# A hybrid decoder layer on one core: the last expert item put on its tokens by a product, GpSimd adding two row tiles, the router on residual rows, loads ahead of the last row store, value products first

## What was changed

- Tail: the last item is no longer scattered. `match` (128 x 512) holds in rows 0 to 95 a one where the column's token is the slot's token, and in rows 96 to 127 the transposed gate table; `ys_bias` holds in rows 0 to 95 the last item's scaled rows and in rows 96 to 127 `b_down`. One product of the two gives bias and last item together, in eight banks. The left half of the rows is scaled by ScalarE, the right by VectorE. `sum_rows` is read back after the scatter of the item before. VectorE adds tiles 0 and 1 of it ahead of the products, GpSimd tiles 2 and 3. The load of `g_final` and the table load for the square root stand earlier.
- Router: TensorE transposes the residual rows `res` instead of the normed ones; the gain `g_ffn` is multiplied into the router weight (it comes in with the small vectors, transposed), and one over the root into the logits. For the last row tile ScalarE does the norm behind the copies for the router, scales the rows, and GpSimd multiplies them with the gain.
- SP: the last row tile is stored behind the four weight loads; `b_down` is loaded after the output products.
- TensorE: products of ones with ones (`warm`), which nobody reads, at five places of the router and routing.
- VectorE: the split of the first item's rows stands inside the chain of tables; the copy `e_no` stands earlier.
- Attention: the value products stand ahead of the log-weights, and GpSimd masks an item one step earlier, ahead of its sum.

The diff, cut to its core (indentation reduced):

```diff
+VECS = 32 + KD
...
-dense = view(ring, at, NT, E); at += NT * E
-b_down_sb = view(ring, at, D, rows=E); at += D
-gates_T = view(ring, LATE_AT + KEYS * E, NT, P, rows=E)
-assert KEYS * E + NT * P <= D + KD * E
+dense = view(ring, at, NT, E)
...
+dense_wide = [view(ring, at + (i + 1) * E - P, P) for i in range(NT)]; at += NT * E
+assert KEYS * E + P <= D + KD * E
+token_no = view(ring, at, T); at += T
...
+match = view(ring, at, T); at += T
+assert SLOTS + E == P
...
-vec_rows = view(ring, ROWS_AT + 3 * D, P, rows=32)
+vec_rows = view(ring, ROWS_AT + 3 * D, P, rows=VECS)
...
+ys_bias = view(misc, at, D)
...
-vecT = sb("vecT", [P, 32])
-G_MIX, G_ATT, G_CONV, CONV_W, CONV_B = 0, 8, 12, 16, 28
+vecT = sb("vecT", [P, VECS])
+G_MIX, G_ATT, G_CONV, CONV_W, CONV_B, G_FFN = 0, 8, 12, 16, 28, 32
...
+LAST_BANKS = (0, 1, 2, 3, 6, 7, 4, 5)
...
-    for src, at_, n in ((g_mix[0], G_MIX, 8), (g_attn_out[0], G_ATT, 4), (g_conv_out[0], G_CONV, 4), (conv_b[0], CONV_B, 4)):
+    for src, at_, n in ((g_mix[0], G_MIX, 8), (g_attn_out[0], G_ATT, 4), (g_conv_out[0], G_CONV, 4), (conv_b[0], CONV_B, 4), (g_ffn[0], G_FFN, KD)):
...
-    sp_.dma_start(b_down_sb, b_down[0]).then_inc(late_in, 16)
...
-    for i in range(NT):
+    def store_row(i):
...
         sp_.wait_ge(row_ready, i + 1)
         sp_.dma_start(ffn_rows[i * P:(i + 1) * P, :], rows2[i % 2]).then_inc(row_stored[i], 16)
+    for i in range(NT - 1):
+        store_row(i)
     sp_.wait_ge(outp, 2 * NT)
+    sp_.dma_start(ys_bias[SLOTS:P, :], b_down[0]).then_inc(bd_in, 16)
     for g in range(6, KD):
         load_gu(0, g)
     for g in range(2):
         load_dn(0, g)
+    store_row(NT - 1)
     sp_.wait_ge(logit_done, NT)
     sp_.wait_ge(xs_in, 16)
...
-    sp_.wait_ge(pair_used, through(full, PAIRS - 1, GU_PAIRS))
+    sp_.wait_ge(pair_used, full * PAIRS + PAIRS)
...
-    sp_.wait_ge(y_out, full * 16 + 48)
+    sp_.wait_ge(y_out, full * 16 + 32)
...
-    pe.wait_ge(vec_in, 5 * 16)
-    pe.transpose(banks[4][:, 0:32], vec_rows[:, :], ident[0:32, 0:32]).then_inc(vec_turned, 1)
+    pe.wait_ge(vec_in, 6 * 16)
+    pe.transpose(banks[4][:, 0:VECS], vec_rows[:, :], ident[0:VECS, 0:VECS]).then_inc(vec_turned, 1)
...
-        if 2 <= s < NI + 2:
-            log_weights(s - 2)
-            log_weights(s - 1)
-        if s + 1 in unit_at:
-            project(unit_at[s + 1])
...
         if s >= 4:
             attend(s - 4)
             attend(s - 3)
+        if 2 <= s < NI + 2:
+            log_weights(s - 2)
+            log_weights(s - 1)
+        if s + 1 in unit_at:
+            project(unit_at[s + 1])
...
     def turn_row_tile(i):
-        pe.wait_ge(row_ready, i + 1)
+        pe.wait_ge(res_added, 2 * (i + 1))
...
-            mm = pe.transpose(banks[4 + c // 4][:, (c % 4) * P:(c % 4 + 1) * P], rows2[i % 2][:, c * P:(c + 1) * P], ident[:, :])
+            mm = pe.transpose(banks[4 + c // 4][:, (c % 4) * P:(c % 4 + 1) * P], res[:, i, c * P:(c + 1) * P], ident[:, :])
...
-            pe.wait_ge(late_in, 64)
+            pe.wait_ge(gain_in, 1)
...
+    def warm(n, at=7):
...
+        for _ in range(n):
+            pe.matmul(banks[at][:, 0:P], ones[:, :], ones[:, :], start=True, stop=True)
...
+    warm(6)
     turn_row_tile(NT - 1)
+    warm(3)
     router(NT - 1)
+    warm(14)
...
+    warm(5)
     sum_ids(0)
+    warm(20, 0)
     pe.wait_ge(idx_copied, 1)
     pe.wait_ge(xs_in, 16)
...
-                mm = pe.transpose(banks[6][0:E, i * P:(i + 1) * P], dense[:, i, :], ident[:, :])
+                mm = pe.transpose(banks[6][:, i * P:(i + 1) * P], dense_wide[i], ident[:, :])
...
+    pe.wait_ge(bd_in, 16)
+    pe.wait_ge(match_ready, 1)
+    pe.wait_ge(last_left, 1)
...
-        if m >= 4:
-            pe.wait_ge(base_ready, m - 3)
-        pe.matmul(banks[m % 4][:, :], gates_T[:, m // 2, :], b_down_sb[:, (m % 2) * 512:(m % 2 + 1) * 512],
+        if m == 1:
+            pe.wait_ge(last_right, 1)
+        pe.matmul(banks[LAST_BANKS[m]][:, :], match[:, (m // 2) * P:(m // 2 + 1) * P], ys_bias[:, (m % 2) * 512:(m % 2 + 1) * 512],
...
-            act.wait_ge(row_turned, i - 1)
-        act.activation(rows2[i % 2], res[:, i, :], ACT.Square, accum_out=ss[:, i:i + 1]).then_inc(row_sq, 1)
-        act.wait_ge(row_sq, i + 1)
-        act.activation(rs[:, i:i + 1], ss[:, i:i + 1], ACT.Ln, scale=1.0 / D, bias=eps_t[:, :]).then_inc(row_var, 1)
-        act.wait_ge(row_var, i + 1)
-        act.activation(rs[:, i:i + 1], rs[:, i:i + 1], ACT.Exp, scale=-0.5).then_inc(row_root, 1)
...
+        def row_norm():
...
+            act.activation(rows2[i % 2], res[:, i, :], ACT.Square, accum_out=ss[:, i:i + 1]).then_inc(row_sq, 1)
+            act.wait_ge(row_sq, i + 1)
+            act.activation(rs[:, i:i + 1], ss[:, i:i + 1], ACT.Ln, scale=1.0 / D, bias=eps_t[:, :]).then_inc(row_var, 1)
+            act.wait_ge(row_var, i + 1)
+            act.activation(rs[:, i:i + 1], rs[:, i:i + 1], ACT.Exp, scale=-0.5).then_inc(row_root, 1)
...
+        if i < NT - 1:
+            row_norm()
...
+        if i == NT - 1:
+            row_norm()
+            act.wait_ge(row_root, NT)
+            act.activation(rows2[i % 2], res[:, i, :], ACT.Copy, scale=rs[:, i:i + 1]).then_inc(row_scaled, 1)
...
-    act.wait_ge(pair_used, through(trip, PAIRS - 1, GU_PAIRS))
+    act.activation(rs[:, NT:NT + 1], eps_t[:, :], ACT.Sqrt)
...
-    act.activation(ys, down_banks, ACT.Copy, scale=slot_gate[:, 0:1]).then_inc(ys_ready, 1)
...
-    act.activation(rs[:, NT:NT + 1], eps_t[:, :], ACT.Sqrt)
+    act.wait_ge(pair_used, through(trip, PAIRS - 1, GU_PAIRS))
+    act.activation(ys[:, 0:512], down_banks[:, 0:512], ACT.Copy, scale=slot_gate[:, 0:1]).then_inc(last_left, 1)
...
-        act.wait_ge(final_sum, i + 1)
+        act.wait_ge(base_ready, 2 * (i + 1))
...
-    v.tensor_copy(vecT[:, :], banks[4][:, 0:32]).then_inc(vec_ready, 1)
+    v.tensor_copy(vecT[:, :], banks[4][:, 0:VECS]).then_inc(vec_ready, 1)
...
-    v.wait_ge(late_in, 64)
+    v.wait_ge(late_in, 48)
+    v.tensor_tensor(w_router_sb, w_router_sb, vecT[:, G_FFN:G_FFN + KD].rearrange("p (a b) -> p a b", b=1).to_broadcast([P, KD, E]), ALU.mult).then_inc(gain_in, 1)
+    e_no = late(E)
+    v.tensor_copy(e_no, slot_no[:, 0:E]).then_inc(gain_in, 1)
...
+        if i >= 1:
+            v.wait_ge(logit_done, i)
+            v.scalar_tensor_tensor(out=logits[:, i - 1, :], in0=banks[6][:, 0:E], scalar=rs[:, i - 1:i], in1=b_router_b,
+                                   op0=ALU.mult, op1=ALU.add).then_inc(route, 1)
+        if i == NT - 1:
+            break
...
-        if i >= 1:
-            v.wait_ge(logit_done, i)
-            v.tensor_tensor(logits[:, i - 1, :], banks[6][:, 0:E], b_router_b, ALU.add).then_inc(route, 1)
+    v.wait_ge(row_root, NT)
...
-    v.tensor_tensor(logits[:, NT - 1, :], banks[6][:, 0:E], b_router_b, ALU.add).then_inc(route, 1)
+    v.scalar_tensor_tensor(out=logits[:, NT - 1, :], in0=banks[6][:, 0:E], scalar=rs[:, NT - 1:NT], in1=b_router_b,
+                           op0=ALU.mult, op1=ALU.add).then_inc(route, 1)
...
+    v.wait_ge(gain_in, 2)
...
-    e_no = late(E)
-    v.wait_ge(slots_ready, 1)
-    step(v.tensor_copy(e_no, slot_no[:, 0:E]))
...
+    def lower_turned(dst, upper_done, n, done):
...
+        v.wait_ge(upper_done, n + 1)
+        upper_part, lower_part = (dst[:, i, :, :].rearrange("p (a b) c -> p a (b c)", b=4) for i in range(2))
+        v.tensor_tensor(lower_part, turn_banks, upper_part.bitcast(F32), ALU.subtract).then_inc(done, 1)
...
+    v.wait_ge(row_ready, NT)
...
+    lower_turned(xsT, xsT_hi, 0, xsT_lo)
...
-    def lower_turned(dst, upper_done, n, done):
...
-        v.wait_ge(upper_done, n + 1)
-        upper_part, lower_part = (dst[:, i, :, :].rearrange("p (a b) c -> p a (b c)", b=4) for i in range(2))
-        v.tensor_tensor(lower_part, turn_banks, upper_part.bitcast(F32), ALU.subtract).then_inc(done, 1)
...
-    lower_turned(xsT, xsT_hi, 0, xsT_lo)
...
-            v.tensor_copy(gates_T, banks[6][0:E, :].rearrange("p (a b) -> p a b", b=P)).then_inc(dense_ready, 1)
+            v.wait_ge(tokens_ready, 2)
+            v.tensor_copy(match[SLOTS:P, :], banks[6][SLOTS:P, :]).then_inc(dense_ready, 1)
...
-    v.wait_ge(y_out, trip * 16 + 32)
-    v.tensor_copy(row_idx[:, :], row_tab[:, bass.ds(trip + 1, 1)]).then_inc(row_moved, 1)
-    for m in range(2 * NT):
-        v.wait_ge(bias_done, m + 1)
-        o = res[:, m // 2, (m % 2) * 512:(m % 2 + 1) * 512]
-        v.tensor_tensor(o, banks[m % 4][:, :], o, ALU.add).then_inc(base_ready, 1)
-    v.wait_ge(base_ready, 2 * NT)
+    v.tensor_copy(slot_g[:, 2:3], row_tab[:, bass.ds(trip + 1, 1)]).then_inc(picked, 1)
+    v.wait_ge(picked, 1)
+    v.tensor_scalar(match[0:SLOTS, :], token_no[0:SLOTS, :], slot_g[:, 2:3], None, ALU.is_equal).then_inc(match_ready, 1)
...
+    for i in range(2):
+        combine(i)
+    v.wait_ge(final_sum, 2)
+    v.wait_ge(y_out, trip * 16 + 32)
+    v.wait_ge(slot_gate_ready, trip + 2)
+    v.wait_ge(pair_used, through(trip, PAIRS - 1, GU_PAIRS))
```

(35 more changed lines are left out.)

## What the kernel has to compute

```python
def reference(x, meta_tokens, g_mix, w_in, ..., g_final):      # x (1, 512, 1024), 16 meta tokens ahead
    h = concat(meta, x)
    n = rms_norm(h, g_mix)
    q, k, v, cb, cc, cx = split(n @ w_in)                       # w_in (1024, 3072)
    att  = stick_breaking_attention(q, k, v)                    # 8 heads of 64, key blocks of 128
    conv = cb * (conv_w3(cc * cx) + conv_b)
    h = h + concat(rms_norm(att, g_attn_out), rms_norm(conv, g_conv_out)) @ w_out
    xf = rms_norm(h, g_ffn)
    logits = xf @ w_router + b_router                           # 32 experts, top 4
    gates = softmax(top_logit)
    hid = clamped_swiglu(xf[rows] @ w_gu[e] + b_gu[e])          # per routed (token, expert)
    h = h + sum(gate * (hid @ w_down[e] + b_down[e]))
    return rms_norm(h, g_final)[:, 16:]
```

## The kernel as it stood

| what | us |
|---|---|
| median of 3 runs (1549.6 to 1553.49) | 1550.62 |
| the profiled execution | 1549.3 |
| its span, first to last instruction | 1547.6 |
| TensorE busy | 1475.5 (95%) |
| VectorE busy | 1228.2 (79%) |
| ScalarE busy | 996.3 (64%) |
| GpSimd busy | 378.9 (24%) |

### Profiler output for the unedited kernel

The page is one execution under the profiler, slowest core; times in us unless marked ns, Lnnn a source line. Parts: engine busy times, 40 slices in busy tenths (PEclk is TensorE's granted clock), DMA queues, the critical chain, the costliest instruction groups (busy, mean ns, idle before and its releaser), DMA issues.

```text
span 1547.6 us, 21067 instructions
## 1 busy us (share of the span) xinstructions
PE 1475.5 (95%) x6887; PEld 1016.1 (66%) x6887; DVE 1228.2 (79%) x1136; ACT 996.3 (64%) x796; POOL 378.9 (24%) x309
## 2 busy tenths in 40 slices
PE   5989989996999999999999999999999999999995
PEld 5866654454666666666766766666666766666662
DVE  4233454336899999999999999999999999999995
ACT  4234333232677777777777777777777777777773
POOL 3002222001222222223332222222223333222221
PEclk9999999996999999999999999999999999999997
DMA  8301002517899999999999999999999999999954
GB/s 297 105 6 46 10 1 108 198 48 279 312 371 367 376 375 361 373 375 371 367 352 377 361 387 369 372 376 364 367 372 363 377 368 367 360 387 362 388 195 143
DMA packets 92873, 454.73 MB, mean 294 GB/s; under 512 B 11358, under 2 KB 11728, under 8 KB 60080
## 3 DMA queue, kind: packets, MB, share of 16 engines
q1 hardware_dynamic: 84320, 432.37, 73.0%
q0 software_dynamic: 8528, 22.04, 6.4%
HBM read 438.93 MB, written 20.12 MB: 297 GB/s over the span
## 4 chain that ended last, share of the span: by engine, by line
PE 80%; DVE 2%; ACT 1%; DMA 1%; issue 0%; POOL 0%; POOLq 0%; ACTq 0%; DVEq 0%
PE bank L709 70%; PE bank L672 4%; PE bank L703 3%; PE bank L724 1%; PE bank L564 1%; PE bank L661 0%; DMA sum_rows<-misc,row_idx 0%; PE bank L697 0%; PE bank L651 0%; DVE ring L1431 0%; PE bank L621 0%; DVE res L1425 0%; DMA ring<-sum_rows 0%; ACT ring L1002 0%; DVE parts L1348 0%
## 5 line engine op out<-in xcount | busy, mean ns | idle before, releaser
L709 PE MATMUL bank<-parts 128*96 128x512 f32 x3072 | 993.1, 398 | 2.2 <-ACT misc L954 2.2
L1200 DVE TENSOR_TENSOR low<-ring,parts 128x2048 fp32r<-128x2048 f32 x384 | 870.4, 2288 | 73.7 <-ACT parts L908 73.7
L908 ACT ACTIVATE parts<-ring 128x2048 fp32r<-128x2048 f32 x384 | 738.7, 1924 | 276.1 <-PE bank L709 276.0
L709 PEld LDWEIGHTS bank<-parts 128*96 128x96 f32 x3072 | 498.7, 162 | 223.5 <-issue 15.8
L709 PE MATMUL bank<-low,parts 128*96 128x512 f32 x1536 | 608.7, 396 | 0.0
L709 PEld LDWEIGHTS bank<-low,parts 128*96 128x96 f32 x1536 | 249.2, 162 | 99.1
L1534 POOL DMA_INDIRECT misc<-ffn_rows,tok_idx x32 | 79.8, 2493 | 644.3 <-DVE tok_idx L1290 644.3
L553 PE MATMUL bank<-parts 128*128 128x512 f32 (+4 forms) x888 | 152.3, 331 | 6.6 <-DVE misc L1091 3.2
L553 PEld LDWEIGHTS bank<-parts 128*128 128x128 f32 (+1 forms) x888 | 129.8, 192 | 32.0 <-DVE parts L1046 9.5
L1557 POOL DMA_INDIRECT gate_rows_sb<-gate_rows,gate_idx x32 | 88.0, 2750 | 25.0 <-POOL gate_idx L1554 25.0
L1046 DVE TENSOR_TENSOR parts<-ring,parts 128x512 fp32r<-128x512 f32 x40 | 28.4, 709 | 67.6 <-ACT parts L812 67.6
(11 more groups left out here) (208 smaller groups left out, 874.9 us busy)
## 6 DMA issues: line engine op xcount, KB each, us to landing
ring<-in_w_gu_dram SPq DMA_DIRECT2D x256, 1024.0 KB, 7.4
ring<-in_w_down_dram SPq DMA_DIRECT2D x128, 1024.0 KB, 7.1
ring<-in_w_in_dram SPq DMA_DIRECT2D x6, 2048.0 KB, 9.2
ring<-in_w_out_dram SPq DMA_DIRECT2D x1, 4096.0 KB, 12.8
res<-in_x_dram SPq DMA_DIRECT2D x4, 512.0 KB, 5.2
sum_rows<-misc SPq DMA_DIRECT2D x4, 512.0 KB, 12.4
ffn_rows<-ring SPq DMA_DIRECT2D x4, 512.0 KB, 3.9
ring<-sum_rows SPq DMA_DIRECT2D x4, 512.0 KB, 4.9
```

The source lines that it names most:

```text
L709: mm = pe.matmul(out_bank[0:SLOTS, :], lhs[:, x_half, k, :], w[:, q * 512:(q + 1) * 512], start=(start and n == 0), stop=(stop and n == 2))
L908: act.activation(stage[:, g % STAGES, :, :], src, ACT.Copy).then_inc(hi_done, step_of(it, g))
L1200: v.tensor_tensor(dst, src, stage[:, g % STAGES, :, :].bitcast(F32), ALU.subtract).then_inc(lo_done, step_of(it, g))
```

## Measured

New time over old: 0.9907, so faster.

The changed kernel took 1537.04 us (median of six runs, 1532.04 to 1540.58) against 1550.11 for the kernel before beside it: a ratio of 0.9907, 95% interval 0.989 to 0.9923. Forecast was 1538, so the time was met to 1 us; its terms were not all met, as the stages show. The profiled execution of the changed kernel took 1534.63 us; a second one, made for the experiments, took 1535.93.

The account below looks back on a forecast made before the run. TensorE's products bound the expert loop, which the diff leaves alone; attention, router step and tail can move. Start +0.3, attention -1.5, router -3.1 and tail -6.9 give -11.2 from 1549.3: 1538 us, range 1530 to 1546.

Parts of the forecast that it names:

- Start, +0.3: Start of the kernel: one more small DMA ahead of TensorE's first transpose costs 0.3 us, between 0 and 0.6.
- Attention, −1.5: Attention stage: value products put first no longer wait for GpSimd's mask, saving 1.5 us of 5.6 us of waits.
- rival (d): Attention stage: every pair's second scores wait for ScalarE's newest exponential, making the kernel slower, 1555.6 us; chance 0.04.
- the working in four of six places: Attention stage: new order reworked with row times, saving about 1.0 us at 137, nothing at 165, 0.6 at 217, 0.1 at 255 to 272.
- Last tile and router, −3.1 with the clock: Last residual add to first expert products: first bias product 2.1 us earlier, plus 1.0 from a higher clock.
- The block: Router: VectorE's subtraction L1238 waits for GpSimd's product with the gain, leaving 2.0 of the logits' 3.9 us.
- The row store "just fits": Ahead of the first expert's gather: the last row store, behind 4.1 MB of loads, ends near 355 to 357 us.
- rival (a): Router: block, late warm-ups or a store behind its loads leave 0.5 of 3.1 us, time 1540.7; chance 0.15.
- Loop, 0: Expert loop: TensorE's products are the chain and the diff does not touch them, so no time changes.
- Tail, −6.9: Behind the last expert product: scatter and read-back leave the path and VectorE becomes the bound, saving 6.9 us.
- Rival (c): Tail: its products run at half clock, gaining 3.1 us instead of 6.9, time 1541.9; chance 0.08.
- Rival (e): Whole change: parts take no effect, loop starting no earlier and read-back staying behind the scatter, 1549 us; chance 0.06.

Follow-up runs that it names:

- run 2: Changed kernel with TensorE's attention order of the kernel before, only GpSimd's new mask-ahead-of-sum order kept; 1534.17 us, ratio 0.9899.
- run 4: Changed kernel with GpSimd's three fills put ahead of its wait for the scaled row; 1533.98 us.
- run 8: Changed kernel without any of the warm-up products; 1539.82 us.
- run 1: Changed kernel with the attention stage back in its old order on TensorE and GpSimd; 1540.59 us, ratio 0.9936.
- run 3: Changed kernel with the last row tile's norm ahead of the copies and its scaled row made by VectorE, without GpSimd's product; 1535.73 us.
- run 12: Kernel of run 11 without the six warm-up products ahead of the last tile's transposes; 1534.49 us.
- run 6: Changed kernel with only the tail put back: last item scattered, VectorE adding bias products and all four tiles; 1541.24 us.
- run 5: Changed kernel with the edits of run 3, the last row store ahead of the weight loads, and the attention order of run 2; 1532.53 us.
- run 11: Kernel of run 5 with the last item's gate gather ahead of the scatter and VectorE's first final product behind the third tile's adds; 1534.43 us.

## Afterwards

### Why the prediction was right, and where it missed

**Start, +0.3: not seen.** The first transpose started at 10.85 instead of 10.95, the lower of the two ends that were named. Over traces with the same start it comes between 9.91 and 11.48, so 0.3 us cannot be told from chance there.

**Attention, −1.5: the wait right, its cure and its size wrong.** The waits for the mask went and a wait for ScalarE's exponential came, as told, and rival (d) fell: the longest is 1.1 us, in seven waits and not in twenty pairs. The measured −3.3 (−3.9) is inside the range of +1.5 to −4, but with luck: the half clock's part is 1.7 us larger than in the kernel before, and without it the gain is 5.0 (5.6). What was mis-sized is the working in four of six places, which gave 1.7 in all: it counted waits, and it left out most of the 2.4 us of busy time that the separated value products cost. And the saving was put down to TensorE's order ("put first, they find their masks ready"); run 2 shows that GpSimd's alone gives as much. TensorE's new order alone was not tried, and could not run: GpSimd's sums would wait for log-weights queued behind value products that wait for the masks behind those sums.

**Last tile and router, −3.1 with the clock: −2.2 (−2.8).** The logits gained 3.25 of the 3.9: the router took 1.99 and not 1.71, the six warm-ups 1.42 and not 1.3, and the rest lies in handovers that the sum left out. The block was there, 1.36 us at L1283 (1.9 forecast, from the logits at another distance), and it is a lock in the sense that the prediction weighed. By the Trainium skill (SBUF — State Buffer, "SBUF: two separate sides") whichever starts first, a GpSimd instruction that reads SBUF or a VectorE one with two inputs there, keeps the shared pair for its whole instruction; the traces agree, with L1283 ending at 348.31 and the product at 348.28. The step that failed is the count of what lies on GpSimd: the product is one instruction, and the fills queued behind it are three more, of which one blocked L1285 for 0.9 (run 4). The five warm-ups were late by 0.7 in one execution and in time in the other (+0.4 forecast). So the index came 17.7 us (17.0) after T0 and not 16.5. The row store "just fits": it landed 15.6 us after T0, where 13.8 to 15.8 was worked out, and the gather started at 18.7. The forecast of 2.1 without the clock's part became 1.1 to 1.6, so some of rival (a) came true. The stage behind gave 1.2 where 1.0 was put down to the clock; but run 8, without a warm-up, has 0.8 of it too (29.23 against 30.02), so the warm-ups are not shown to be worth more than 0.4.

**Loop, 0: missed in one execution.** In the kernel before the clock was at half from 398.3 to 401.7, at the first bias product of the loop. In the profile of the changed kernel the loop had the full clock throughout, which gave 1.4 us; in the second execution the clock was at half from 1504.5 to 1507.9 instead, and the loop took as long as before. In runs 1, 3, 8 and 12 it took 3 us more than before (1127.5 to 1127.6), with half clock at its entry and again near its end, so what this term gives is chance.

**Tail, −6.9: −7.6 (−8.1).** By its own mechanism (run 6). The parts: TensorE started 1.3 us behind the last expert product (0.9 in the second execution) and not 0.75, which is the latency from ScalarE's half and, in the profile, the gate. That gate is a miss: the prediction did not ask what VectorE's two early adds would hold up on GpSimd. VectorE then took 11.4 us from its first add to the end where 12.4 was worked out, because the two adds of tiles 2 and 3 take 1.28 together and not 1.4, and a reciprocal with its product 1.39 and not 1.5 where it follows an add. The 0.3 (0 to 2.4) for a product that meets GpSimd's add was 0 in the profile, as none met it, and 1.8 in run 5. Rival (c) fell: the sixteen products took 7.11 us, with each next add 0.17 behind its product. Rival (e) fell with runs 1 and 6.

The sum was thus closer than its terms, and that it met the median to 1 us is luck. Against the forecast the profiled execution has the start 0.4 better, attention 1.8, the loop 1.4 and the tail 0.7, and the router 0.8 worse: together 3.5 us under the 1538.1. The median lies 2.4 above this execution, which covers most of that.

### What to carry to other kernels

Moving an instruction to GpSimd moves what is queued behind it too: ask of each of them, a fill or a copy included, which VectorE instruction in SBUF stands beside it on the path, and of VectorE's moved instructions what they hold up on GpSimd. Where two engines hand work to one another in a ring, test each engine's order by itself where it can run; here GpSimd's alone was enough. And before a step is made earlier, look up what the queue holds at the new moment: here it was a store behind 4 MB of loads, and then a gather among them.

### What the runs showed of the hardware

- A fill on GpSimd of 96x1024, which reads nothing, held up a VectorE copy of 128x32 for 0.9 us (0.17 to 1.07), and it goes the other way too: GpSimd's copy of 96x1 took 0.18 us in run 6, with VectorE idle, 0.97 in the changed kernel beside a VectorE add, and 2.31 in run 11 beside a VectorE subtraction of two SBUF tensors.
- The same instructions showed their half-clock stretches at different places from execution to execution: in the attention stage of the changed kernel, and of the runs that leave that stage as it is, they came to 3.4 to 10.0 us; in the second execution the clock was also at half from 26 to 30 us (granted 0.51, and 0.99 in the profile) and from 1504.5 to 1507.9. The expert loop took 1123.3 us in four traces without half clock in it, 1124.6 to 1124.8 in six with 1.7 us of it by the part of the clock, and 1127.5 to 1127.6 in four with 4.6 to 4.8. Why it falls where it does in one execution and not in the next was not tried.
- That does not explain the spread of 1532 to 1541 us of the changed kernel: its execution of 1540.58 us had a mean granted clock of 0.988, that of 1535.14 us one of 0.987. Another 4 us of difference lie ahead of the first scores, which start between 100.2 and 104.1 us in the traces. The projections there took 72.0 us in the profile and 74.6 in run 2, both at the full clock and with TensorE shown as busy throughout, with 124 and 88 GB/s moved from 50 to 75 us; what makes the difference stays open.
- The same gather of gates took 3.6 us to land in the kernel before, with 28 GB/s moved in that stretch, and 5.96 in the changed kernel, with the read-back of 2 MB issued 1.3 us behind it and 247 GB/s moved.
